# The last tile's second half of the down projection in two pieces of 256 columns, and the final scaling shared by ScalarE and VectorE

## The chip, the cores and the metric

One Trainium2 chip, all 8 cores, each on its own share of the batch with no exchange between them. The metric is the device time in microseconds of the slowest core, median over runs. Each core has TensorE (matmuls), VectorE, ScalarE, GpSimd and SyncE (which here only issues transfers), and transfers run on 16 engines of their own.

## The reference, cut to what matters

```python
def rmsnorm(x, g):
    y = x32 * lax.rsqrt(jnp.mean(x32 * x32, axis=-1, keepdims=True) + NORM_EPS)
    return (y * g.astype(jnp.float32)).astype(x.dtype)

    # mixing half of the layer: retention and short convolution, output projection, residual
    x = x + jnp.concatenate([o_ret, o_conv.astype(x.dtype)], axis=-1) @ w_out
    h2 = rmsnorm(x, norm2_g)
    x = x + (jax.nn.silu(h2 @ w_gate) * (h2 @ w_up)) @ w_down
    # after the layer
    y_prompt = rmsnorm(hp, norm_f_g)
    y_sample = rmsnorm(hs, norm_f_g)
```

The rows are 1024 wide. A core has one prompt of 2048 tokens and 128 sample tokens, 2176 rows, that is 17 tiles of 128 rows. The hidden width of the feed-forward is 2816, 22 chunks of 128. What matters here is the last line of work of the last tile: down projection, residual, sum of squares, reciprocal root, scaling by row factor and by gain, store.

## The kernel before, in words

The order of the work is written out by hand in a table of letters (`_work`, from line 52 on). Every engine walks the same list `WORK` and does its own part of each step; semaphores connect them. Mixing comes first, then the feed-forward in ten passes over groups of three or four tiles: passes 0 to 4 use the first 8 hidden chunks (`wdnA`), passes 5 to 9 the other 14 (`wdnB`). The last pass, 9, has the tiles 14, 15 and 16; tile 16 (the sample tokens) is `CLOSING`, the one that ends last.

The steps of the last pass that concern us:

- **D** (TensorE line 652, VectorE line 995): one bank of the down projection, 128 rows by 512 columns, 14 matmuls into one of four banks, and VectorE's add of it to the residual tile `xr`. `dstep` says which tile and which half step k is.
- **E** (ScalarE lines 665 and 783, GpSimd lines 1039, 1041 and 1107 to 1112): the sum of squares with ScalarE, then epsilon and the power -0.5 with GpSimd, which gives `rstd`, one factor for each row. For tile 16 each half is squared alone, and GpSimd adds the two sums.
- **U** (VectorE line 1002, SyncE lines 1270 to 1274): `xr` times `rstd` times the gain `gfb`, and the store to `y`. For tile 16 VectorE scales the halves one after the other, and SyncE stores each alone. SyncE takes a U step four places later in the list than the other engines.

`filled` and `drained` are the waits for a full and for an emptied bank, `settle` is an engine's wait for its own earlier results. In the last pass the list reads, in the order of time: the two halves of tile 14 and the first of tile 15, E of 14, the second of 15, U of 14, the first half of 16, E of 15, the second half of 16, U of 15, E of 16, U of 16.

Of the kernel before, what the change touches and what calls it, by code (L numbers as in the profile page):

```python
# [8 lines left out]
AF = mybir.ActivationFunctionType  # L9
ALU = mybir.AluOpType  # L10

D = 1024
# [54 lines left out]
def _work():  # L67
    text = FIRST
    for g in (1, 2):
        text += (MIDDLE.replace("n", str(g)).replace("m", str(g + 1)).replace("o", str(g - 1))  # L70
                 .format("S4" if g == 1 else "", "R0.34" if g == 1 else "", "C4" if g == 1 else ""))
    text += LAST + DRAIN + FIRST_PASS
    for g in range(5, 10):
        n = len(PASSES[g])
        if g == 5:
            text += "F5*4 I5*4 F5*%d " % (2 * NFB - 20)
        else:
            text += "F%d*2 U%d F%d*%d I%d*%d F%d*8 " % (g, g - 1, g, 2 * NFB - 10, g, n, g)
        text += "D%d*2 " % g + "D{0} E{0} D{0} U{0} ".format(g) * (n - 1) + "E%d " % g
    text += "U9"  # L80
    count, out = {}, []
    for word in text.split():
        name, _, times = word.partition("*")
        if "." in name:
            out.append((name[0], int(name[1]), 5 * int(name[3]) + int(name[4])))
            continue
        for _ in range(int(times or 1)):
            k = count.get(name, 0)
            count[name] = k + 1
            out.append((name[0], int(name[1]), k))  # L90
    return out
# [20 lines left out]

def dstep(g, k):
    return (k % 4, k // 4) if g == 0 else (k // 2, k % 2)


# [112 lines left out]
def build_program():  # L229
# [42 lines left out]
    with ExitStack() as st:  # L272
# [11 lines left out]
        mhalf = sb(st, "mhalf", [4])  # L284
        ss = sb(st, "ss", [3 * NT + 1])
        ms = sb(st, "ms", [3 * NT])
# [109 lines left out]

        qk_done, vblk_done, gn_done, pool_own = sem("qk_done"), sem("vblk_done"), sem("gn_done"), sem("pool_own")
        rs_done = [sem("rsx_done"), sem("rsh_done"), sem("rsy_done")]

# [70 lines left out]
        def tensor_program(pe):  # L470
# [35 lines left out]
            for stage, g, k in WORK:  # L506
# [135 lines left out]
                elif stage == "D":  # L642
                    s, half = dstep(g, k)
                    f0, f1 = ffn_range(g)
                    wd = wdnA if g < 5 else wdnB
                    if g in (0, 5):
                        pe.wait_ge(wdn_in[2 * (g // 5) + half], 16)
                    bk, done = bank_for(("d", g, s, half))
                    for fc in range(f0, f1):
                        if k == 0 and fc in (f0, f1 - 2, f1 - 1):  # L650
                            drained(pe, ("f", g, max(fc, f1 - 3), 1))
                        ins = pe.matmul(bk[:, :], lhsT=aT[:, a_slot(g, fc), s * 128:(s + 1) * 128],  # L652
                                        rhs=wd[:, fc - f0, half * 512:(half + 1) * 512], start=(fc == f0), stop=(fc == f1 - 1))
                    ins.then_inc(done, 1)


        def scalar_program(act):
# [24 lines left out]
            for stage, g, k in WORK:  # L682
# [91 lines left out]
                elif stage == "E":  # L774
                    t = T[k]
                    drained(act, ("d", g, k, 0))
                    if t == CLOSING:
                        act.wait_ge(*prior.pop())
                        for half in range(2):
                            drained(act, ("d", g, k, half))  # L780
                            part = slice(half * 512, (half + 1) * 512)
                            c = 2 * NT + t if half == 0 else 3 * NT
                            act.activation(out=junk[:, part], in_=xr[k][:, part], func=AF.Square, scale=1.0 / 32.0,
                                           accum_out=ss[:, c:c + 1]).then_inc(sq_done[2], 1)
                    else:
                        drained(act, ("d", g, k, 1))
                        square(2, EO[t], t, xr[k][:, :])


        def vector_program(dve):  # L790
# [45 lines left out]
            for stage, g, k in WORK:  # L836
# [153 lines left out]
                elif stage == "D":  # L990
                    s, half = dstep(g, k)
                    bk = filled(dve, ("d", g, s, half))
                    dve.wait_ge(xb_in[s], 16 * IO[g, s])
                    part = xr[s][:, half * 512:(half + 1) * 512]
                    dve.tensor_tensor(out=part, in0=bk[:, :], in1=part, op=ALU.add).then_inc(free_sem(("d", g, s, half)), 1)  # L995
                elif stage == "U":
# [3 lines left out]
                    c = 2 * NT + t  # L1000
                    for part in (slice(0, 512), slice(512, 1024)) if t == CLOSING else (slice(0, 1024),):
                        dve.scalar_tensor_tensor(out=xr[k][:, part], in0=xr[k][:, part], scalar=rstd[:, c:c + 1],
                                                 in1=gfb[:, part], op0=ALU.mult, op1=ALU.mult).then_inc(y_done, 1)


        def gpsimd_program(pool):
# [54 lines left out]
            for stage, g, k in WORK:  # L1061
# [42 lines left out]
                elif stage == "E" and T[k] == CLOSING:  # L1104
# [4 lines left out]
                    pool.wait_ge(sq_done[2], NT + 1)  # L1109
                    mark(pool.tensor_tensor(out=ms[:, c:c + 1], in0=ms[:, c:c + 1], in1=ss[:, 3 * NT:3 * NT + 1], op=ALU.add))  # L1110
                    settle()
                    pool.tensor_tensor(out=rstd[:, c:c + 1], in0=ms[:, c:c + 1], in1=mhalf[:, 0:1],
# [23 lines left out]
        def sync_program(sp):  # L1136
# [97 lines left out]
            def soon(stage, g, k):  # L1234
# [31 lines left out]
                elif stage == "U":  # L1266
                    t = T[k]
                    sp.wait_ge(y_done, EO[t] + 1)
                    if t == CLOSING:
                        sp.dma_start(out=y_d[t * 128:(t + 1) * 128, 0:512], in_=xr[k][:, 0:512]).then_inc(y_out[k], 16)  # L1270
                        sp.wait_ge(y_done, EO[t] + 2)
                        sp.dma_start(out=y_d[t * 128:(t + 1) * 128, 512:1024], in_=xr[k][:, 512:1024]).then_inc(y_out[k], 16)
                    else:
# [21 lines left out]
            for s in range(4):  # L1295
                sp.wait_ge(y_out[s], 16 * (sum(s < len(T) for T in FFN) + int(s == FFN[-1].index(CLOSING))))
            for q in (cvp_out, cvs_out, rp_out):
# [55 lines left out]
```

## Time and profile before

| | us |
|---|---|
| median of 3 runs | 840.38 (840.20 to 841.74) |
| the profiled execution | 840.42 |
| its span, slowest core (6) | 838.4 |
| the other cores' spans | 834.3 to 838.0 |
| TensorE busy | 805.6 (96%) |
| VectorE busy | 369.4 (44%) |
| ScalarE busy | 202.9 (24%) |
| GpSimd busy | 176.5 (21%) |

The span runs from the first to the last instruction of a core; the execution takes about 2 us more than the span of the slowest one. Busy shares are averages over the whole span. Times in the rows below count from the start of the span of core 6. The granted clock of TensorE is given as a share of 2.4 GHz.

### The profile page before, as it was taken

How to read it: one execution, taken by the hardware profiler on the slowest of the kernel's cores; microseconds unless marked ns; L12 is line 12 of the kernel's file. 1: busy time of each engine (PE TensorE's matmuls, PEld its weight loads, DVE VectorE, ACT ScalarE, POOL GpSimd, SP SyncE). 2: the span in 40 equal slices, each digit the busy share in tenths (PEclk: the TensorE clock that was granted, in tenths of full speed). 3: DMA queues.
4: the chain of work that ended last, by engine and by line, in shares of the span. 5: the costliest groups of instructions: out<-in, count | busy, mean ns of one | idle time of the engine just before them, and what ended most of it. 6: DMA issues, size and time to landing. Idle time of an engine off the chain costs nothing.

```text
span 838.4 us, 13539 instructions; the slowest of 8 cores (834.3 to 838.4 us)
## 1 busy us (share of the span) xinstructions
PE 805.6 (96%) x4381; PEld 414.7 (49%) x4436; DVE 369.4 (44%) x700; ACT 202.9 (24%) x428; POOL 176.5 (21%) x288
## 2 busy tenths in 40 slices
PE   3999999999999999999999999999999999999996
PEld 1455555455555454444455554444444465564552
DVE  1545886976785587432323322222312421422323
ACT  4166234233322323121010010111211211111211
POOL 3452254534532535100120100000000100100001
PEclk9999999999999999999999999999999999999999
DMA  8999857756857879999799895660310130310401
GB/s 193 166 187 229 176 109 200 201 149 152 222 151 118 174 180 212 192 211 181 159 185 241 115 209 167 89 201 19 127 56 1 56 122 1 112 40 26 126 1 75
DMA packets 118056, 115.91 MB, mean 138 GB/s; under 512 B 45091, under 2 KB 99875, under 8 KB 117990
## 3 DMA queue, kind: packets, MB, share of 16 engines
q1 hardware_dynamic: 75158, 74.95, 33.3%
q0 software_dynamic: 37936, 26.74, 24.8%
q10 hardware_dynamic: 4896, 13.37, 4.7%
q8 instruction: 38, 0.62, 0.3%
q14 instruction: 28, 0.23, 0.1%
HBM read 95.84 MB, written 35.72 MB: 157 GB/s over the span
## 4 chain that ended last, share of the span: by engine, by line
PE 87%; DVE 5%; issue 3%; DMA 2%; POOL 1%; ACT 1%; DVEq 0%; ACTq 0%; POOLq 0%
PE pb L480 63%; PE pb L652 19%; DMA w_in<-w_in 2%; PE pb L606 1%; DVE Ccp L830 1%; PE pT L497 1%; DVE hb L982 1%; DVE u L905 1%; DVE oT L821 0%; DVE Ccp L827 0%; PE pb L488 0%; POOL grstd L1053 0%; PE pS L567 0%; PE pO L577 0%; PE pI L583 0%
## 5 line engine op out<-in xcount | busy, mean ns | idle before, releaser
L480 PE MATMUL pb<-h2T,gu 128*128 128x384 bf16 (+1 forms) x1760 | 326.2, 347 | 0.0
L480 PEld LDWEIGHTS pb<-h2T,gu 128*128 128x128 bf16 x1760 | 172.1, 98 | 151.9
L988 DVE TENSOR_TENSOR aT<-pb,sgg 128x384 bf16<-128x384 f32 (+1 forms) x110 | 67.2, 611 | 229.6 <-PE pb L480 228.9
L773 ACT ACTIVATE sgg<-pb 128x384 bf16<-128x384 f32 (+1 forms) x110 | 58.6, 532 | 314.4 <-PE pb L480 311.7
L480 PE MATMUL pb<-h1T,w_in 128*128 128x512 bf16 x498 | 117.8, 383 | 1.2 <-DVE xr L974 0.4
L652 PE MATMUL pb<-wdnB,aT 128*128 128x512 bf16 x464 | 102.1, 379 | 0.6
L480 PE MATMUL pb<-w_in,h1T 128*128 128x512 bf16 x373 | 90.3, 387 | 7.6 <-DMA w_in<-w_in 4.8
L995 DVE TENSOR_TENSOR xr<-pb,xr 128x512 f32<-128x512 f32 x68 | 47.0, 692 | 107.6 <-PE pb L652 107.6
L1039 POOL TENSOR_SCALAR ms<-ss 128x1 f32<-128x1 f32 x50 | 11.7, 234 | 386.0 <-ACT junk L665 385.5
L480 PEld LDWEIGHTS pb<-h1T,w_in 128*128 128x128 bf16 x512 | 49.2, 99 | 57.0 <-issue 3.7
L652 PEld LDWEIGHTS pb<-wdnB,aT 128*128 128x128 bf16 x476 | 46.6, 98 | 55.9
L665 ACT ACTIVATE junk<-xr 128x1024 bf16<-128x1024 f32 x35 | 37.0, 1058 | 143.8 <-DVE xr L995 93.0
L480 PEld LDWEIGHTS pb<-w_in,h1T 128*128 128x128 bf16 x384 | 37.3, 99 | 52.3 <-issue 12.8
L652 PE MATMUL pb<-wdnA,aT 128*128 128x512 bf16 x265 | 58.3, 379 | 0.4
L480 PE MATMUL pb<-w_out,oT 128*128 128x512 bf16 x249 | 57.8, 379 | 0.6 <-issue 0.3
L1083 POOL TENSOR_TENSOR qk_tok<-ra,rm 128x256 bf16<-128x256 f32 x34 | 30.4, 893 | 61.0 <-DVE rm L869 60.9
L652 PEld LDWEIGHTS pb<-wdnA,aT 128*128 128x128 bf16 x272 | 26.6, 98 | 31.8
L480 PEld LDWEIGHTS pb<-w_out,oT 128*128 128x128 bf16 x256 | 24.6, 98 | 28.5 <-issue 0.4
L678 ACT ACTIVATE on<-pO,gnmr,grstd 128x128 bf16<-128x128 f32 x68 | 25.6, 460 | 38.2 <-POOL gnmr L1055 19.3
L974 DVE TENSOR_TENSOR xr<-pb,xr 128x512 f32<-128x512 f32 x34 | 23.4, 689 | 23.1 <-PE pb L480 21.7
L867 DVE TENSOR_TENSOR ra<-pb,cs_sb 128x512 f32<-128x512 f32 x34 | 23.4, 688 | 19.4 <-PE pb L480 11.9
L1041 POOL TENSOR_TENSOR rstd<-ms,mhalf 128x1 f32<-128x1 f32 x50 | 28.5, 569 | 7.4 <-POOL ms L1039 0.2
(115 smaller groups left out, 586.1 us busy)
## 6 DMA issues: line engine op xcount, KB each, us to landing
xr<-x_s SPq DMA_DIRECT2D x34, 512.0 KB, 7.4
xr<-x SPq DMA_DIRECT2D x19, 512.0 KB, 5.2
x_s<-xr ACTq DMA_DIRECT2D x17, 512.0 KB, 5.6
x_s<-xr SPq DMA_DIRECT2D x17, 512.0 KB, 3.9
y<-xr SPq DMA_DIRECT2D x16, 512.0 KB, 2.6
xin<-x SPq DMA_DIRECT2D x14, 512.0 KB, 6.3
w_in<-w_in POOLq DMA_DIRECT2D x7, 1024.0 KB, 26.3
gu<-w_gate POOLq DMA_DIRECT2D x11, 512.0 KB, 9.6
```

The costliest lines, as they stand in the source:

```text
L480: ins = pe.matmul(bk[:, 0:N], lhsT=lhsT, rhs=rhs, start=(i == 0), stop=(i == len(chunks) - 1))
L652: ins = pe.matmul(bk[:, :], lhsT=aT[:, a_slot(g, fc), s * 128:(s + 1) * 128], rhs=wd[:, fc - f0, half * 512:(half + 1) * 512], start=(fc = ...
L665: act.activation(out=junk[:, :], in_=src, func=AF.Square, scale=1.0 / 32.0, accum_out=ss[:, c:c + 1]).then_inc(sq_done[kind], 1)
L678: ins = act.activation(out=on[:, h * 128:(h + 1) * 128], in_=pO[:, h, :], func=AF.Identity, scale=grstd[:, h:h + 1], bias=gnmr[:, h:h + 1])
L773: act.activation(out=sgg[n % 2][:, 0:N], in_=bk[:, 0:N], func=AF.Silu).then_inc(free_sem(("f", g, fc, 0)), 1)
L867: dve.tensor_tensor(out=ra[i % 2][:, :].rearrange("p (h t d) -> p h t d", h=4, t=2), in0=ps4, in1=cos, op=ALU.mult)
L974: dve.tensor_tensor(out=part, in0=bk[:, :], in1=part, op=ALU.add).then_inc(free_sem(("o", t, half)), 1)
L988: dve.tensor_tensor(out=aT[:, a_slot(g, fc), 0:N], in0=bk[:, 0:N], in1=sgg[FO[g, fc] % 2][:, 0:N], op=ALU.mult).then_inc(free_sem(("f", g, ...
L995: dve.tensor_tensor(out=part, in0=bk[:, :], in1=part, op=ALU.add).then_inc(free_sem(("d", g, s, half)), 1)
L1039: mark(pool.tensor_scalar(out=ms[:, c:c + 1], in0=ss[:, c:c + 1], scalar1=EPS, scalar2=None, op0=ALU.add))
L1041: pool.tensor_tensor(out=rstd[:, c:c + 1], in0=ms[:, c:c + 1], in1=mhalf[:, 0:1], op=ALU.pow).then_inc(rs_done[kind], 1)
L1083: pool.tensor_tensor(out=dst[:, :, 0, :], in0=ra4[:, :, 0, :], in1=rm4[:, :, 0, :], op=ALU.subtract)
```

## The change

The second half of tile 16's down projection (columns 512 to 1023) is no longer one bank of 512 columns but two pieces of 256. Each piece has its own 14 matmuls, its own bank, its own add, its own square and its own sum, so GpSimd adds three partial sums. Behind each of the two adds VectorE multiplies the piece by the gain into another tile, `xr[3]`. When `rstd` is there, ScalarE multiplies these 512 columns by it and issues their store itself; VectorE scales columns 0 to 511 as before, and SyncE stores them. U of tile 15 now stands ahead of the two pieces in the list. The tile of the sums `ss` has one column more.

```diff
-        text += "D%d*2 " % g + "D{0} E{0} D{0} U{0} ".format(g) * (n - 1) + "E%d " % g
-    text += "U9"
+        if g < 9:
+            text += "D%d*2 " % g + "D{0} E{0} D{0} U{0} ".format(g) * (n - 1) + "E%d " % g
+    text += "D9*3 E9 D9 U9 D9 E9 U9 D9*2 E9 U9"
...
 def dstep(g, k):
+    if g == 9 and k == 6:
+        return 2, 2
     return (k % 4, k // 4) if g == 0 else (k // 2, k % 2)
+
+def dcols(g, s, part):
+    if g == 9 and s == 2:
+        return (slice(0, 512), slice(512, 768), slice(768, 1024))[part]
+    return slice(part * 512, (part + 1) * 512)
...
-                        ins = pe.matmul(bk[:, :], lhsT=aT[:, a_slot(g, fc), s * 128:(s + 1) * 128],
-                                        rhs=wd[:, fc - f0, half * 512:(half + 1) * 512], start=(fc == f0), stop=(fc == f1 - 1))
+                        ins = pe.matmul(bk[:, 0:part.stop - part.start], lhsT=aT[:, a_slot(g, fc), s * 128:(s + 1) * 128],
+                                        rhs=wd[:, fc - f0, part], start=(fc == f0), stop=(fc == f1 - 1))
...
-                        for half in range(2):
+                        for half in range(3):
                             drained(act, ("d", g, k, half))
-                            part = slice(half * 512, (half + 1) * 512)
-                            c = 2 * NT + t if half == 0 else 3 * NT
+                            part = dcols(g, k, half)
+                            c = 2 * NT + t if half == 0 else 3 * NT + half - 1
...
+                elif stage == "U" and T[k] == CLOSING:
+                    c = 2 * NT + CLOSING
+                    act.wait_ge(last_done, 2)
+                    act.wait_ge(rs_done[2], NT)
+                    act.activation(out=xr[3][:, 512:1024], in_=xr[3][:, 512:1024], func=AF.Copy,
+                                   scale=rstd[:, c:c + 1]).then_inc(last_done, 1)
+                    act.wait_ge(last_done, 3)
+                    act.dma_start(out=y_d[CLOSING * 128:(CLOSING + 1) * 128, 512:1024], in_=xr[3][:, 512:1024]).then_inc(y_out[3], 16)
...
-                    part = xr[s][:, half * 512:(half + 1) * 512]
-                    dve.tensor_tensor(out=part, in0=bk[:, :], in1=part, op=ALU.add).then_inc(free_sem(("d", g, s, half)), 1)
+                    c = dcols(g, s, half)
+                    part = xr[s][:, c]
+                    dve.tensor_tensor(out=part, in0=bk[:, 0:c.stop - c.start], in1=part, op=ALU.add
+                                      ).then_inc(free_sem(("d", g, s, half)), 1)
+                    if g == 9 and s == 2 and half:
+                        drained(dve, ("d", g, s, half))
+                        dve.tensor_tensor(out=xr[3][:, c], in0=part, in1=gfb[:, c], op=ALU.mult).then_inc(last_done, 1)
...
-                    for part in (slice(0, 512), slice(512, 1024)) if t == CLOSING else (slice(0, 1024),):
-                        dve.scalar_tensor_tensor(out=xr[k][:, part], in0=xr[k][:, part], scalar=rstd[:, c:c + 1],
-                                                 in1=gfb[:, part], op0=ALU.mult, op1=ALU.mult).then_inc(y_done, 1)
+                    part = slice(0, 1024)
+                    if t == CLOSING:
+                        part = slice(0, 512)
+                    dve.scalar_tensor_tensor(out=xr[k][:, part], in0=xr[k][:, part], scalar=rstd[:, c:c + 1],
+                                             in1=gfb[:, part], op0=ALU.mult, op1=ALU.mult).then_inc(y_done, 1)
...
+                    settle()
+                    pool.wait_ge(sq_done[2], NT + 2)
+                    mark(pool.tensor_tensor(out=ms[:, c:c + 1], in0=ms[:, c:c + 1], in1=ss[:, 3 * NT + 1:3 * NT + 2], op=ALU.add))
...
-                        sp.wait_ge(y_done, EO[t] + 2)
-                        sp.dma_start(out=y_d[t * 128:(t + 1) * 128, 512:1024], in_=xr[k][:, 512:1024]).then_inc(y_out[k], 16)
```

The end of VectorE's instructions before, from the adds of tile 14 and the first half of tile 15 on. `xr<-pb,xr` is the add of a bank to the residual, `xr<-xr,rstd,gfb_sb` the scaling:

```order
L995 TENSOR_TENSOR xr<-pb,xr 128x512 x4
L1002 SCALAR_TENSOR_TENSOR xr<-xr,rstd,gfb_sb 128x1024
L995 TENSOR_TENSOR xr<-pb,xr 128x512 x2
L1002 SCALAR_TENSOR_TENSOR xr<-xr,rstd,gfb_sb 128x1024
L1002 SCALAR_TENSOR_TENSOR xr<-xr,rstd,gfb_sb 128x512 x2
L272 UNCONDITIONAL_BRANCH
```

And now:

```order
L1016 TENSOR_TENSOR xr<-pb,xr 128x512 x4
L1029 SCALAR_TENSOR_TENSOR xr<-xr,rstd,gfb_sb 128x1024
L1016 TENSOR_TENSOR xr<-pb,xr 128x512
L1029 SCALAR_TENSOR_TENSOR xr<-xr,rstd,gfb_sb 128x1024
L1016 TENSOR_TENSOR xr<-pb,xr 128x256
L1020 TENSOR_TENSOR xr<-xr,gfb_sb 128x256
L1016 TENSOR_TENSOR xr<-pb,xr 128x256
L1020 TENSOR_TENSOR xr<-xr,gfb_sb 128x256
L1029 SCALAR_TENSOR_TENSOR xr<-xr,rstd,gfb_sb 128x512
L282 UNCONDITIONAL_BRANCH
```

The scaling of tile 15 (the second row of 128x1024) stood behind both halves of tile 16 and stands between the first half and the first piece now. The pieces have an add and a multiply by the gain each, and one scaling of 512 columns is left.

The end of ScalarE's instructions before, from the squares of pass 8 on (`junk,ss<-xr` is a square with its sum, `sgg<-pb` the activation of the gate in pass 9):

```order
L665 ACTIVATE junk,ss<-xr 128x1024 x3
L773 ACTIVATE sgg<-pb 128x384 x14
L665 ACTIVATE junk,ss<-xr 128x1024 x2
L783 ACTIVATE junk,ss<-xr 128x512 x2
L272 UNCONDITIONAL_BRANCH
```

And now:

```order
L677 ACTIVATE junk,ss<-xr 128x1024 x3
L785 ACTIVATE sgg<-pb 128x384 x14
L677 ACTIVATE junk,ss<-xr 128x1024 x2
L795 ACTIVATE junk,ss<-xr 128x512
L795 ACTIVATE junk,ss<-xr 128x256 x2
L804 ACTIVATE xr<-xr,rstd 128x512
L807 DMA y<-xr 128x512
L282 UNCONDITIONAL_BRANCH
```

The square of tile 16's second half is two squares of 256 columns, and behind them there are a scaling of 512 columns and its store, the first that ScalarE issues since the mixing.

## Rows read from the trace of the kernel before

**Rows 1.** The page: its head, and the chain of waits by engine.
```profile
span 838.4 us, 13539 instructions; the slowest of 8 cores (834.3 to 838.4 us)
...
PE 87%; DVE 5%; issue 3%; DMA 2%; POOL 1%; ACT 1%; DVEq 0%; ACTq 0%; POOLq 0%
```

**Rows 2.** Timeline of core 6: start, duration, instruction, [idle before <-releaser].
```profile
827.28 6.38 SPq L1274 DMA_DIRECT2D y<-xr  x2
...
827.83 0.57 POOL L1041 TENSOR_TENSOR rstd<-ms,mhalf 128x1 f32<-128x1 f32 x1
828.34 0.69 DVE L995 TENSOR_TENSOR xr<-pb,xr 128x512 f32<-128x512 f32 x1 [1.14 <-PE pb L652]
...
831.36 0.69 DVE L995 TENSOR_TENSOR xr<-pb,xr 128x512 f32<-128x512 f32 x1 [2.33 <-PE pb L652]
...
832.14 0.63 ACT L783 ACTIVATE junk<-xr 128x512 bf16<-128x512 f32 x1 [2.19 <-DVE xr L995]
...
833.01 0.28 POOL L1110 TENSOR_TENSOR ms<-ms,ss 128x1 f32<-128x1 f32 x1 [2.68 <-ACT junk L783]
833.43 0.57 POOL L1112 TENSOR_TENSOR rstd<-ms,mhalf 128x1 f32<-128x1 f32 x1
834.10 1.41 DVE L1002 SCALAR_TENSOR_TENSOR xr<-xr,rstd,gfb_sb 128x512 f32<-128x512 f32 x2 [0.86 <-POOL rstd L1112]
834.93 0.33 SPq L1270 DMA_DIRECT2D y<-xr  x1
835.59 0.33 SPq L1272 DMA_DIRECT2D y<-xr  x1
```

**Rows 3.** Groups by shape (busy us, mean ns); last, line 488 alone in one stretch.
```profile
L995 DVE TENSOR_TENSOR xr<-pb,xr 128x512 f32<-128x512 f32 x68 | 47.0, 692 | 107.6 <-PE pb L652 107.6
L652 PEld LDWEIGHTS pb<-wdnB,aT 128*128 128x128 bf16 x476 | 46.6, 98 | 55.9
...
L665 ACT ACTIVATE junk<-xr 128x1024 bf16<-128x1024 f32 x35 | 37.0, 1058 | 143.8 <-DVE xr L995 93.0 <-DVE xr L974 45.4 <-DMA xr<-x 5.1
...
L1002 DVE SCALAR_TENSOR_TENSOR xr<-xr,rstd,gfb_sb 128x1024 f32<-128x1024 f32 x16 | 20.4, 1277 | 0.3
L707 ACT ACTIVATE v_tok<-pb,sig_sb 128x128 bf16<-128x128 f32 x68 | 19.5, 375 | 35.0 <-PE pb L480 34.9
...
L488 PE MATMUL pb<-h1s,w_in 128*128 128x128 bf16 x128 | 7.8, 219 | 0.0
...
L1002 DVE SCALAR_TENSOR_TENSOR xr<-xr,rstd,gfb_sb 128x512 f32<-128x512 f32 x2 | 1.4, 748 | 0.9 <-POOL rstd L1112 0.9
...
L783 ACT ACTIVATE junk<-xr 128x512 bf16<-128x512 f32 x2 | 1.3, 630 | 4.1 <-DVE xr L995 4.1
...
L738 ACT ACTIVATE ra<-pI 128x128 f32<-128x128 f32 x4 | 0.8, 272 | 0.0
...
71.00:77.00 6.00, 1.95 (x32) 1.83 (x32) 1.00 1.05 267
```

**Rows 4.** Stretches: length, busy PE PEld DVE ACT POOL, clock, DMA share, GB/s.
```profile
828.60:831.60 3.00, 2.58 (x12) 0.98 (x10) 0.67 (x2) 0.72 (x2) 0.22 (x1) 1.00 0.26 107
835.50:836.00 0.50, 0.00 (x0) 0.00 (x0) 0.02 (x1) 0.00 (x0) 0.00 (x0) 0.50 0.43 164
836.00:836.50 0.50, 0.00 (x0) 0.00 (x0) 0.00 (x0) 0.00 (x0) 0.00 (x0) 0.50 1.03 385
836.50:837.00 0.50, 0.00 (x0) 0.00 (x0) 0.00 (x0) 0.00 (x0) 0.00 (x0) 0.50 0.98 389
837.00:837.50 0.50, 0.00 (x0) 0.00 (x0) 0.00 (x0) 0.00 (x0) 0.00 (x0) 0.50 0.29 111
```

**Rows 5.** Stores by stretch: us to landing; last, those that ScalarE issued at line 766.
```profile
y<-xr SPq DMA_DIRECT2D x2, 512.0 KB, 2.7
...
y<-xr SPq DMA_DIRECT2D x1, 256.0 KB, 2.0
...
DMA to landing us min/median/max: 2.0/4.8/9.7
```

More of the change, by code:

```diff
@@ L284, in build_program @@
         mhalf = sb(st, "mhalf", [4])
-        ss = sb(st, "ss", [3 * NT + 1])
+        ss = sb(st, "ss", [3 * NT + 2])
         ms = sb(st, "ms", [3 * NT])
@@ L397, in build_program @@
         qk_done, vblk_done, gn_done, pool_own = sem("qk_done"), sem("vblk_done"), sem("gn_done"), sem("pool_own")
+        last_done = sem("last_done")
         rs_done = [sem("rsx_done"), sem("rsh_done"), sem("rsy_done")]
@@ L645, in tensor_program @@
                     wd = wdnA if g < 5 else wdnB
+                    part = dcols(g, s, half)
                     if g in (0, 5):
@@ L1295, in sync_program @@
             for s in range(4):
-                sp.wait_ge(y_out[s], 16 * (sum(s < len(T) for T in FFN) + int(s == FFN[-1].index(CLOSING))))
+                sp.wait_ge(y_out[s], 16 * (sum(s < len(T) for T in FFN) + int(s == 3)))
             for q in (cvp_out, cvs_out, rp_out):
```

## The prediction

> **What bounds the kernel now.** I read the page first. The span is 838.4 us on core 6, and 87% of the chain that ended last is TensorE [rows 1]. The end of the kernel is different, so next I read the timeline of its last 11 us in order of time [rows 2]. The reader should see one single-file chain there. TensorE finishes the last bank of 512 columns, and VectorE adds it to the residual at 831.36. ScalarE squares that half at 832.14, GpSimd adds the two partial sums at 833.01 and raises to the power at 833.43. VectorE scales the first half from 834.10 and then the second, and SyncE issues the two stores at 834.93 and 835.59. Nothing else is left to run beside this chain, so a step in it that gets shorter should show in full, unless something later takes it back. The last view is the transfer traffic of this stretch [rows 4, 5], because the chain ends in a store and not in an instruction.
>
> **The layout and the rest of the kernel.** The change touches nothing ahead of the last 16 us. The additional column of the sums' tile is absorbed by the alignment of the tile behind it (32 bytes, so every later tile keeps its address); I cost the rest at nothing.
>
> **TensorE: 14 matmuls of 512 columns become 28 of 256.** The columns are the same; the weight loads double. The adds at 828.34 and 831.36 are 3.02 us apart [rows 2], so one matmul of 512 columns takes 216 ns, 213 ns of it its columns at 2.4 GHz (the granted clock is 1.00 in the stretch to 831.6, in which TensorE ends [rows 4]). How a shorter matmul with its own weight load runs is shown by the 32 of 128 columns at line 488, the nearest form: 1.95 us in all with a weight load for each, and 219 ns is one matmul's whole length [rows 3], so (1.95 - 0.22) / 31 = 56 ns each, which is 53 ns of columns and 2.5 ns more. The weight load is hidden even under 53 ns. So 256 columns should take 107 + 2.5 = 109 ns, and 28 of them 3.06 us: **+0.03 us**. It cannot be below 0. The upper bound, weight loads that are not hidden, is a rival below.
>
> **VectorE's last add is half as wide.** The only pair of widths of one operation on these tiles is line 1002: 1277 ns for 1024 columns and 748 ns for 512 [rows 3], 1.03 ns a column. The add takes 692 ns, so 256 columns less should give 0.43 us: **-0.27 us**. Bounds: nothing gained if it were all fixed cost, 0.35 us if it were all columns.
>
> **ScalarE's last square is half as wide.** 1058 ns for 1024 columns and 630 ns for 512 [rows 3], 0.84 ns a column: **-0.21 us**, bounds 0 and 0.32. GpSimd's add and power behind it stay what they are (833.01 to 834.00).
>
> **What is added beside the chain.** VectorE: the scaling of tile 15 (1.28 us) is moved ahead of the piece for columns 512 to 767. Its factor is ready at 827.83 + 0.57 = 828.40 [rows 2], so it starts right behind the add of 828.34, at about 829.0, and ends at 830.3. That piece is full at about 828.3 + 1.53 = 829.85 and waits 0.4 us for VectorE; its add (0.43 us) runs to about 830.7, and the new multiply by the gain (as wide, and with a handover of 0.1 us ahead of it) to about 831.2. The last piece is full at 831.39. The slack is about 0.2 us; were it gone, the last add would be late by what is missing, one for one, and ScalarE, GpSimd and both stores with it. ScalarE squares the piece from 830.8 to 831.4 with its readout and is free 0.4 us before the last add ends (831.8); GpSimd adds its sum by 831.7, 0.9 us before the last sum is due. The second multiply runs from 831.85 to 832.3 while GpSimd works. So all these cost nothing by themselves. In SyncE's queue tile 15's store leaves at about 830.3 and no longer at 833.3 (the second of the pair that the row of 827.28 merges): its data is through 3 us before the last stores begin.
>
> **The two halves at the same time.** Before, VectorE does both halves and the second store leaves 0.66 us after the first. Now ScalarE multiplies the second half by the row factor. This exact instruction is not in the trace. The square of 512 columns takes 630 ns, and a factor read per row adds about 100 ns (375 against 272 ns at 128 columns, lines 707 and 738 [rows 3]), so about 0.73 us, with 0.63 and 0.83 as bounds: as good as VectorE's 0.75. Both stores leave about 0.83 us after the power, the second 0.66 us earlier than by VectorE alone. Is that worth 0.66 us? The traffic says no [rows 4]. Data of the first store begins at about 835.79 (164 GB/s over the half microsecond is 82 KB, 0.21 us at 385 GB/s), 0.86 us after its issue, and from there to 837.14 the transfer engines are busy without a gap (1.03 and 0.98), carrying 0.52 MB at 385 to 389 GB/s. The second store already queues right behind the first. Two issued together have the same 0.52 MB to move from the same start, so the last byte depends on the first issue alone: **0.00 us**. The landings say the same [rows 5]: a store of 256 KB lands 2.0 us after its issue, one of 512 KB 2.7 us. Before: 835.59 + 2.0 = 837.59. After: 834.48 + 2.7 = 837.18. That is 0.41 us less, where the traffic's way gives the 0.45 us of the chain. The bounds of this term are 0 and -0.66. ScalarE's queue as the issuer is not a worry of its own: at its best a 256 KB store from there lands in 2.0 us, too [rows 5], and it may leave up to 0.66 us behind SyncE's before the last byte moves.
>
> The Trainium skill, "DMA: Bandwidth & Descriptors", section "Issuing engines are not separate DMA queues", says that transfers started by different engines end up on the same 16 transfer engines, and that starting them from several at once saves only the time to start them. By that rule the sum stays at 0.45 us; without it 0.66 us more would be due, the rival of two free transfers. The busy shares of 1.03 and 0.98 agree with it.
>
> **The sum.** +0.03 - 0.27 - 0.21 + 0.00 = -0.45 us. The profiled execution took 840.42 us (838.4 of span and 2.0 around it), which is 0.04 above the median of the three runs, 840.38. So 840.38 - 0.45 = **839.9 us**. With all bounds in favour it is 0.35 + 0.32 + 0.66 = 1.3 us less (839.1), with all against nothing less or a little more (840.4).
>
> **The rivals.**
> *The second store is worth its 0.66 us.* The two issuers' transfers run side by side faster than one behind the other. Then -0.45 - 0.66 = -1.11, 839.3 us. For it: a store of 256 KB lands in 2.0 us [rows 5], with its own data only. Against it: no gap in the traffic between the two.
> *The gain is spent.* ScalarE's half comes late: its instruction waits on two semaphores, then its store waits on its own result. To eat the 0.45 us its store must leave 0.66 + 0.45 = 1.1 us behind SyncE's, or the slack of 0.2 us on VectorE be overrun by 0.45. 840.4 us. For it: four more handovers of unknown price. Against it: handovers in the rows take 0.08 to 0.14 us.
> *Weight loads come out from under the short matmuls (the slower side).* Place: the 28 matmuls of 256 columns. A weight load takes 98 ns, and the columns of one matmul now cover 107 ns of it, not 213. If each load had to be waited for, a pair would take 205 ns instead of 109, 28 x 0.096 = +2.7 us: 840.4 - 0.45 + 2.7 = 842.6 us. It makes the kernel slower by over 0.2% from a spacing of about 109 + (1.7 + 0.45) / 28 = 185 ns on. Against it: the 56 ns of line 488.
> *The change doesn't do what it says.* In the order of instructions it does: the pieces, the moved scaling and ScalarE's store are there, and I give this no chance of its own.
>
> **How the numbers follow.** A measurement of this kernel can tell about 0.2%, 1.7 us, from no change. Forecast (839.9): 0.64. Second store worth its time (839.3): 0.12. Gain spent (840.4): 0.12. Weight loads (842.6): 0.04. There remains 0.08 for a shift in the other 822 us that no row shows, half of it each way. The first three lie within 0.2%, so faster 0.05, same 0.86, slower 0.09 (0.04 + 0.04, and a little from the gain spent). The range 838.9 to 841.1 holds the first three with their bounds and the spread of an undisturbed pair of runs (840.20 and 840.38); what lies outside it is the weight loads and most of the shifts.
>
> **What would show each step.** In the timeline after: the last add about 3.05 us behind the add of columns 0 to 511, 0.43 us long; the last square about 0.42 us long; from the start of the last add to GpSimd's last sum 1.17 us where it was 1.65. Tile 15's scaling between the two adds, and the first gain multiply ended before the last bank is full. Both stores issued within 0.2 us of each other, and then one unbroken block of traffic of about 1.36 us; the landing of the later store at 2.6 to 2.7 us, not 2.0. I am wrong in the size if the later store lands in 2.0 to 2.1 us, and wrong in the sign if the last two banks take longer than 3.1 us or if VectorE is still multiplying when the last bank is full.

## The result and the profile after

The changed kernel takes 839.67 us (median of 22 runs) against 840.72 us for the kernel before in the same sessions (22 runs). The ratio is 0.9986, with a 95% interval from 0.9980 to 0.9993. So the kernel is 1.2 us faster, with 0.6 to 1.7 us inside the interval. The profiled execution took 839.70 us and its slowest core's span is 838.2 us. In this section and the next, comparisons leave out executions in which one die was slowed down as a whole.

The timeline of the slowest core (4), in the columns of [rows 2]:

```profile
828.24 0.69 DVE L1016 TENSOR_TENSOR xr<-pb,xr 128x512 f32<-128x512 f32 x1 [1.14 <-PE pb L664]
828.85 1.27 DVE L1029 SCALAR_TENSOR_TENSOR xr<-xr,rstd,gfb_sb 128x1024 f32<-128x1024 f32 x1
...
830.04 0.42 DVE L1016 TENSOR_TENSOR xr<-pb,xr 128x256 f32<-128x256 f32 x1
...
830.56 0.43 DVE L1020 TENSOR_TENSOR xr<-xr,gfb_sb 128x256 f32<-128x256 f32 x1
...
831.29 0.42 DVE L1016 TENSOR_TENSOR xr<-pb,xr 128x256 f32<-128x256 f32 x1 [0.31 <-PE pb L664]
831.81 0.42 ACT L795 ACTIVATE junk<-xr 128x256 bf16<-128x256 f32 x1 [0.76 <-DVE xr L1016]
...
832.47 0.19 POOL L1140 TENSOR_TENSOR ms<-ms,ss 128x1 f32<-128x1 f32 x1 [1.07 <-ACT junk L795]
832.80 0.57 POOL L1142 TENSOR_TENSOR rstd<-ms,mhalf 128x1 f32<-128x1 f32 x1
833.46 0.72 ACT L804 ACTIVATE xr<-xr,rstd 128x512 f32<-128x512 f32 x1 [1.14 <-POOL rstd L1142]
833.47 0.75 DVE L1029 SCALAR_TENSOR_TENSOR xr<-xr,rstd,gfb_sb 128x512 f32<-128x512 f32 x1 [1.22 <-POOL rstd L1142]
834.26 0.36 ACTq L807 DMA_DIRECT2D y<-xr  x1
834.29 0.33 SPq L1300 DMA_DIRECT2D y<-xr  x1
```

The last add waits for TensorE (0.31 us of idle time before it), not for VectorE's own queue. It is 0.42 us long and stands 3.05 us behind the add of the first half. Scaling and stores of both halves go side by side. Compared with [rows 2], one row changed that the change does not touch: GpSimd's add of the last sum takes 0.19 us where it took 0.28.

The traffic behind it, in the columns of [rows 4], and the two landings in the columns of [rows 5]:

```profile
835.00:835.50 0.50, 0.00 (x0) 0.00 (x0) 0.00 (x0) 0.00 (x0) 0.00 (x0) 0.50 0.70 274
835.50:836.00 0.50, 0.00 (x0) 0.00 (x0) 0.00 (x0) 0.00 (x0) 0.00 (x0) 0.50 1.01 389
836.00:836.50 0.50, 0.00 (x0) 0.00 (x0) 0.00 (x0) 0.00 (x0) 0.00 (x0) 0.50 0.96 369
836.50:837.00 0.50, 0.00 (x0) 0.00 (x0) 0.00 (x0) 0.00 (x0) 0.00 (x0) 0.50 0.07 17
```

```profile
y<-xr ACTq DMA_DIRECT2D x1, 256.0 KB, 2.9
y<-xr SPq DMA_DIRECT2D x1, 256.0 KB, 3.1
```

It is one block again, begun about 0.85 us after the issue and about 1.4 us long, with both stores in it. The stores leave almost together, and counted from its issue each takes 0.8 to 1.1 us longer to land than a store did before. Core 4 is the worst of the eight: over all of them the later store lands 2.73 to 3.08 us after its issue, 2.88 in the median. The additional time is not in the block. From the first packet of the last two stores to the end of their last one it is 1.55 us (median of 8 cores; 1.57 before). From there to the end of the span it is 1.31 us, where it was 1.21.

To compare kernels whose cores start the last tile at different times, I read from here on three stretches on each of the 8 cores and take the median: from the start of the last add to the first of the last stores, from there to the end of the span, and their sum. Before they are 3.57, 3.56 and 7.14 us (the sum from 7.04 to 7.36); after 2.96, 3.74 and 6.70 us (6.56 to 6.91). The sum is 0.44 us shorter. The last two banks cost 0.03 us more in front of it, so the end of the kernel comes 0.41 us earlier. That is less than the 1.2 us of the timing, and below its interval. The rest shows in a number that no row of the trace holds: the execution's time less the span of its slowest core. It was 1.98 us in 31 runs of the kernel before (1.89 to 2.03) and 1.56 us in 20 runs of the changed one (1.50 to 1.60). The two sets do not touch. I had carried "2.0 around it" over unchanged.

### The profile page after: what moved, and what is told of

The parts are those of the page before. It is cut to its first block, busy times and chain, and to the rows that moved or that the text cites. A ratio compares the mean times of both kernels' runs of the same rounds, so it can differ in the third digit from the quotient of the medians.

```text
span 838.2 us, 13583 instructions; the slowest of 8 cores (835.3 to 838.2 us)
## 1 busy us (share of the span) xinstructions
PE 804.1 (96%) x4395; PEld 415.7 (50%) x4450; DVE 370.8 (44%) x702; ACT 203.7 (24%) x431; POOL 175.4 (21%) x289
## 4 chain that ended last, share of the span: by engine, by line
PE 86%; DVE 5%; issue 3%; DMA 3%; POOL 1%; ACT 1%; DVEq 0%; ACTq 0%; POOLq 0%
PE pb L491 62%; PE pb L664 19%; DMA w_in<-w_in 3%; PE pb L617 1%; DVE Ccp L850 1%; PE pT L508 1%; DVE hb L1002 1%; DVE u L925 1%; POOL grstd L1080 0%; DVE oT L841 0%; DVE Ccp L847 0%; PE pb L499 0%; PE pO L588 0%; PE pS L578 0%; ACT on L690 0%
## 5 line engine op out<-in xcount | busy, mean ns | idle before, releaser
L664 PE MATMUL pb<-wdnB,aT 128*128 128x512 bf16 (+1 forms) x478 | 102.1, 373 | 0.6
L1016 DVE TENSOR_TENSOR xr<-pb,xr 128x512 f32<-128x512 f32 (+1 forms) x69 | 47.2, 684 | 105.5 <-PE pb L664 105.5
L994 DVE TENSOR_TENSOR xr<-pb,xr 128x512 f32<-128x512 f32 x34 | 23.4, 690 | 22.9 <-PE pb L491 22.0
```

Of the source, the lines that this page charges most:

```text
L664: ins = pe.matmul(bk[:, 0:part.stop - part.start], lhsT=aT[:, a_slot(g, fc), s * 128:(s + 1) * 128], rhs=wd[:, fc - f0, part], start=(fc = ...
L1016: dve.tensor_tensor(out=part, in0=bk[:, 0:c.stop - c.start], in1=part, op=ALU.add).then_inc(free_sem(("d", g, s, half)), 1)
```

## The experiments

All were compared with runs of the kernel before on the same chip. This table has what was measured; "outside" is execution less span, median of the runs.

| | ratio to before (95%) | add to 1st store | 1st store to end | sum | outside |
|---|---|---|---|---|---|
| before | 1 | 3.57 | 3.56 | 7.14 | 1.98 |
| changed | 0.9986 (0.9980 to 0.9993) | 2.96 | 3.74 | 6.70 | 1.56 |
| e1 pieces only | 0.9991 (0.9981 to 1.0000) | 3.00 | 3.49 | 6.49 | 1.54 |
| e2 split scaling only | 1.0000 (0.9990 to 1.0010) | 3.45 | 3.69 | 7.13 | 1.95 |
| e3 tile 15 late | 1.0001 (0.9992 to 1.0010) | 3.80 | 4.02 | 7.83 | 1.52 |
| e4 both stores by SyncE | 0.9984 (0.9975 to 0.9994) | 3.00 | 3.56 | 6.56 | 1.54 |
| e5 no second store | 0.9975 (0.9965 to 0.9986) | 3.00 | 2.81 | 5.81 | 1.52 |
| e6 before, TensorE's stream longer | 1.0004 (0.9991 to 1.0018) | 3.57 | 3.55 | 7.11 | 1.95 |
| e7 tile 15 early only | 1.0005 (0.9992 to 1.0018) | 3.48 | 3.50 | 6.98 | 1.98 |
| e8 before, GpSimd's stream longer | 0.9987 (0.9972 to 1.0002) | 3.57 | 3.73 | 7.31 | 1.57 |
| e9 quarters | 0.9985 (0.9973 to 0.9996) | 2.73 | 3.85 | 6.59 | 1.55 |
| e10 before, VectorE's stream longer | 1.0001 (0.9987 to 1.0015) | 3.57 | 3.51 | 7.09 | 1.96 |
| e11 quarters, all by SyncE | 0.9998 (0.9974 to 1.0022) | 2.73 | 3.72 | 6.45 | 1.57 |

### The pieces alone, and the split scaling alone

e1 keeps the pieces and the order of the changed kernel, and gives scaling and stores back to VectorE and SyncE:

```diff
-                    if g == 9 and s == 2 and half:
-                        drained(dve, ("d", g, s, half))
-                        dve.tensor_tensor(out=xr[3][:, c], in0=part, in1=gfb[:, c], op=ALU.mult).then_inc(last_done, 1)
...
-                    part = slice(0, 1024)
-                    if t == CLOSING:
-                        part = slice(0, 512)
+                    for part in (slice(0, 512), slice(512, 1024)) if t == CLOSING else (slice(0, 1024),):
...
-                elif stage == "U" and T[k] == CLOSING:
-                    c = 2 * NT + CLOSING
-                    act.wait_ge(last_done, 2)
...
```

> The two pieces of 256 columns and the earlier scaling of tile 15 as in the changed kernel; VectorE scales both halves of tile 16 one after the other and SyncE stores both, as before. Read on all 8 cores, median: from the start of the last add to the end of the span (7.13 us before, 6.70 us after). Theory P (the narrower last add and square are the gain, the two stores share the transfer engines): first store 2.96 us behind the last add, the second 0.66 us later, it lands 2.1 us after its issue, so the end at 3.62 + 2.9 = 6.5 us, no worse than the changed kernel. Rival S (issuing the stores together is worth 0.66 us): 7.2 us or more. Of the time outside the span (2.0 us before, 1.5 to 1.6 after): 2.0 if it goes with ScalarE's store, 1.5 if it goes with the pieces.

e2 keeps ScalarE's scaling and store and the order, and leaves the second half one bank:

```diff
-    text += "D9*3 E9 D9 U9 D9 E9 U9 D9*2 E9 U9"
+    text += "D9*3 E9 D9 U9 D9 E9 U9 D9 E9 U9"
...
-    if g == 9 and s == 2:
-        return (slice(0, 512), slice(512, 768), slice(768, 1024))[part]
```

> The second half stays one bank of 512 columns with one square; ScalarE scales and stores it, VectorE and SyncE do the first half, and tile 15's scaling stands ahead of the last bank. Theory P: stores leave 3.57 us behind the last add, together, and the later lands 2.9 us after: end at 3.57 + 3.7 = 7.3 us, 0.1 to 0.2 us worse than the 7.13 of before. Rival S: the second store 0.66 us earlier and landing in 2.1 us, end at 6.5 us. Outside the span: 1.5 if it goes with ScalarE's store, 2.0 if it goes with the pieces.

e1's tail is 6.49 us, 0.21 us shorter than that of the changed kernel, though its second store leaves 0.66 us after the first. e2's is 7.13 us, that of the kernel before, though its second store leaves 0.04 us behind the first and not 0.66. The landing of each of e1's stores (both print the same line), and then those of e2:

```profile
y<-xr SPq DMA_DIRECT2D x1, 256.0 KB, 2.0
```

```profile
y<-xr ACTq DMA_DIRECT2D x1, 256.0 KB, 2.8
y<-xr SPq DMA_DIRECT2D x1, 256.0 KB, 2.9
```

What the second store gains by leaving early it loses by landing late. (e2 is 0.17 us better than theory P had it: 0.12 of this is its first store, which leaves 3.45 us behind the last add and not 3.57; e7 shows why below.) So the gain in the tail comes from the pieces, with the moved scaling of tile 15 (e7 has the two apart), and ScalarE's help gives none. The rival S is out: it wanted 7.2 us of e1 and 6.5 us of e2. The tail and the time outside the span go different ways here, too: e1 has 1.54 us outside, e2 1.95.

### Whether the transfer engines are the limit

e5 leaves the store of columns 512 to 1023 of tile 16 out, so that part of the result is not written:

```diff
-                    act.wait_ge(last_done, 3)
-                    act.dma_start(out=y_d[CLOSING * 128:(CLOSING + 1) * 128, 512:1024], in_=xr[3][:, 512:1024]).then_inc(y_out[3], 16)
```

> The changed kernel without the store of tile 16's columns 512 to 1023 (they are scaled but not written). Read on 8 cores, median, from the last add's start to the end of the span (6.70 us in the changed kernel). Theory P (the two stores share transfer engines that are busy without a gap): half the bytes take 0.7 us less and the one store lands 2.1 us after its issue, end at 2.96 + 2.9 = 5.9 us. Rival S (two stores side by side cost what one costs): 6.6 to 6.7 us. Outside the span 1.55 us.

```profile
835.70 0.33 SPq L1298 DMA_DIRECT2D y<-xr  x1
```

```profile
y<-xr SPq DMA_DIRECT2D x1, 256.0 KB, 2.0
```

Alone, the same store lands in 2.0 us. The tail is 5.81 us, 0.89 us shorter than with two stores side by side and 0.68 us shorter than with two one behind the other (e1). Half of 1.36 us of traffic is 0.68.

e4 leaves ScalarE its scaling but gives its store to SyncE:

```diff
-                    act.wait_ge(last_done, 3)
-                    act.dma_start(out=y_d[CLOSING * 128:(CLOSING + 1) * 128, 512:1024], in_=xr[3][:, 512:1024]).then_inc(y_out[3], 16)
...
+                        sp.wait_ge(last_done, 3)
+                        sp.dma_start(out=y_d[t * 128:(t + 1) * 128, 512:1024], in_=xr[3][:, 512:1024]).then_inc(y_out[3], 16)
```

> The changed kernel, but SyncE issues both stores of tile 16, the second as soon as ScalarE's half is ready. Theory P: the second leaves about 0.35 us behind the first, in time for the transfer engines, so the end is that of the changed kernel, 6.6 to 6.7 us from the last add. If ScalarE's own queue is what makes the landings 0.2 us longer after, 6.5 us. Rival S: 0.3 us worse than the changed kernel, 7.0 us. Outside the span: 2.0 if it goes with a store from ScalarE at the end.

The second store leaves 0.42 us behind the first, and from the first to the end it takes 3.56 us, as before the change, where two issuers take 3.74 (3.69 in e2). So two stores interleaved from two queues end about 0.15 us later than the same two in one queue, in this place. This is a difference of medians over the 8 cores, whose values overlap a little (3.60 to 3.94 in the changed kernel, 3.43 to 3.65 in e4). The block of data is 1.55 us long in both; of the time behind it there is 1.31 us with two issuers (in e2, too) and 1.20 with one. Whether it is the second queue or the interleaving was not separated.

### Tile 15's scaling, GpSimd's small add and tile 15's store

e3 is the changed kernel with tile 15's scaling behind the pieces:

```diff
-    text += "D9*3 E9 D9 U9 D9 E9 U9 D9*2 E9 U9"
+    text += "D9*3 E9 D9 U9 D9 E9 D9*2 U9 E9 U9"
```

> The changed kernel with one difference: the scaling of tile 15 stands behind the two pieces again, so VectorE does it while GpSimd makes the last factor, and tile 15's store of 512 KB leaves about 0.7 us ahead of the last two. The last two stores themselves are issued at most 0.1 us later than in the changed kernel. Theory P (16 transfer engines at about 390 GB/s are the limit): the last data wait for tile 15's, which end 0.6 us after the last two would have begun: end at 7.3 us from the last add. Rival (transfers side by side cost nothing): 6.7 to 6.8 us.

The tail became 7.83 us, longer than both theories said. The timeline of its core 0:

```profile
832.52 1.28 DVE L1029 SCALAR_TENSOR_TENSOR xr<-xr,rstd,gfb_sb 128x1024 f32<-128x1024 f32 x1
832.82 1.03 POOL L1140 TENSOR_TENSOR ms<-ms,ss 128x1 f32<-128x1 f32 x1 [1.33 <-ACT junk L795]
833.88 0.34 SPq L1302 DMA_DIRECT2D y<-xr  x1
833.99 0.57 POOL L1142 TENSOR_TENSOR rstd<-ms,mhalf 128x1 f32<-128x1 f32 x1
834.66 0.72 ACT L804 ACTIVATE xr<-xr,rstd 128x512 f32<-128x512 f32 x1 [1.98 <-POOL rstd L1142]
```

GpSimd's add of one column takes 1.03 us, and ends at 833.85, 0.05 us after VectorE's scaling of 1024 columns. The add did not finish while VectorE streamed, on any of the 8 cores. That moves the stores 0.84 us back (3.80 instead of 2.96). The Trainium skill, "SBUF — State Buffer", section "SBUF: two separate sides", describes it: VectorE, in an instruction that reads two operands from SBUF, and GpSimd share a pair of ports as an exclusive lock, and the later one stands still for the whole instruction of the other. This trace agrees, with 1.03 us against 0.19 for the same add.

The remaining 0.28 us (4.02 against 3.74) lie behind the issue. My expectation had only this part: it put it at 0.6 us, a wait of the last two stores behind tile 15's 512 KB, because it had the stores leave 0.8 us earlier. The traffic shows no such wait, in the columns of [rows 4]:

```profile
835.50:836.00 0.50, 0.00 (x0) 0.00 (x0) 0.00 (x0) 0.00 (x0) 0.00 (x0) 0.50 0.98 401
836.00:836.50 0.50, 0.00 (x0) 0.00 (x0) 0.00 (x0) 0.00 (x0) 0.00 (x0) 0.50 0.38 139
836.50:837.00 0.50, 0.00 (x0) 0.00 (x0) 0.00 (x0) 0.00 (x0) 0.00 (x0) 0.50 1.01 393
```

Between tile 15's data and the last two stores' there is a pause, and the last data begin 0.90 us after their issue, where it was 0.85. The last block itself is longer, 1.79 us against 1.55 (medians of 8 cores). What lengthens it was not tested; a candidate comes with e8 below.

That explains the 0.28 us of the kernel before. Its timeline has tile 15's scaling here:

```profile
831.97 1.28 DVE L1002 SCALAR_TENSOR_TENSOR xr<-xr,rstd,gfb_sb 128x1024 f32<-128x1024 f32 x1
```

It ran until 833.25, and the add ended at 833.29 [rows 2]. The add takes 0.28 us on all 8 cores of the kernel before, and of e6, e8 and e10, which keep that order. e7 tests it, as the kernel before with nothing but that scaling moved:

```diff
+        if g < 9:
+            text += "D%d*2 " % g + "D{0} E{0} D{0} U{0} ".format(g) * (n - 1) + "E%d " % g
+    text += "D9*3 E9 D9 U9 D9 E9 U9 D9 E9 U9"
```

> The kernel before with only tile 15's scaling moved ahead of tile 16's second half, which stays one bank, squared, scaled and stored as before. Theory H (GpSimd's small add cannot end while VectorE streams 1024 columns: 0.28 us before and 0.19 us after the change): the add takes 0.19 us, the first store leaves 3.48 us behind the last add instead of 3.57, end at 7.0 us. Rival (the 0.28 us are something else): 3.57 and 7.13 us. Outside the span 1.98 us.

```profile
835.17 0.19 POOL L1111 TENSOR_TENSOR ms<-ms,ss 128x1 f32<-128x1 f32 x1 [2.68 <-ACT junk L784]
835.50 0.57 POOL L1113 TENSOR_TENSOR rstd<-ms,mhalf 128x1 f32<-128x1 f32 x1
```

The add is 0.19 us (on all 8 cores), the first store leaves at 3.48 us, the tail is 6.98 us (6.95 to 7.04): all as theory H had it. The ratio is too coarse to see 0.15 us.

### The 0.42 us outside the span

All kernels with the pieces have 1.50 to 1.60 us outside, e2 and e7 without them 1.91 us and more. The page's third section shows a difference as well, in the packets of queue 14, which carry instructions; after, and then e10 (which stands for all kernels of 1.9 us or more, and has the same number as the kernel before):

```profile
q14 instruction: 29, 0.24, 0.1%
```

```profile
q14 instruction: 28, 0.23, 0.1%
```

The missing packet is not fetched inside the span. Core 6 of the kernel before, the stretch from 838.4 us, where the span ends, to 840 in 40 slices:

```profile
GB/s 0 0 0 0 0 0 0 0 0 0 0 0 0 0 0 0 0 0 0 0 0 0 0 0 205 0 0 0 0 0 0 0 0 0 0 0 0 0 0 0
...
q14 instruction: 1, 0.01, 1.4%
```

It comes at 839.4 us, 1.0 us after the last instruction, and so (0.9 to 1.0 us) on all 8 cores. In the changed kernel it comes at 833.8 us on core 4, when GpSimd has just finished its power. The pieces lengthen the instruction streams of TensorE, VectorE and GpSimd. I lengthened each alone, in the kernel before, with instructions that nobody waits for:

```diff
+            for _ in range(14):
+                pe.matmul(pS[:, 0, 0:64], lhsT=identb[:, :], rhs=identb[:, 0:64], start=True, stop=True)
```

> The kernel before, and behind its last bank 14 matmuls of 64 columns into a bank that nobody reads: TensorE's instruction stream is as much longer as in the changed kernel, all else is as before. Theory Q (the 0.44 us outside the span hang on where the last block of instructions is fetched, a packet of queue 14 at 838 us or later before and at 832 to 834 us with the pieces, and TensorE's stream decides it): 1.55 us outside the span, the packet earlier, the tail as before (7.13 us), 0.45 us less in all. Rival (the number of instructions on VectorE, ScalarE or GpSimd, or the pieces' own shape): 1.98 us outside as before, no gain.

```diff
+                    for i in range(4):
+                        pool.memset(ms[:, i:i + 1], 0.0)
```

> The kernel before, and behind GpSimd's last power four one-column clears that nobody reads, so that only GpSimd's stream of instructions is longer. TensorE's stream alone left the time outside the span at 1.95 us. If GpSimd's stream decides it: 1.55 us outside the span, and the late packet of instructions (838 us or later) is fetched at 832 to 836 us. If another stream does: 1.97 us. The tail stays at 7.1 us from the last add either way.

```diff
+                    if t == CLOSING:
+                        for i in range(4):
+                            dve.memset(rstd[:, i:i + 1], 0.0)
```

> The kernel before, and behind VectorE's last scaling four one-column clears that nobody reads, so that only VectorE's stream of instructions is longer. If VectorE's stream decides it: 1.55 us outside the span and the late packet of instructions earlier. If another stream does: 1.97 us. The tail stays at 7.1 us from the last add either way.

TensorE's and VectorE's left the time outside at 1.95 and 1.96 us (11 and 7 runs). GpSimd's brought it to 1.57 us (1.50 to 1.59 in 7 runs). The counts in the traces agree. GpSimd has 576 instructions in every kernel with the longer time, 579 in those with the pieces and 580 in e8, while VectorE's and ScalarE's do not part the two groups: e10 has one more of VectorE than e1, and e2 two more of ScalarE, and both keep the longer time. Its traffic in the last stretch, over the whole of the last stores:

```profile
DMA  9899999996205989998989840000000000000000
GB/s 393 360 426 393 393 426 360 426 393 262 66 0 197 410 344 410 344 426 328 459 328 426 344 148 16 33 16 0 0 0 0 0 0 0 0 0 0 0 0 0
...
q1 hardware_dynamic: 422, 1.01, 51.7%
q14 instruction: 1, 0.01, 0.5%
```

The stretch is 835 to 840 us of core 0, whose span ends at 839.5. The first block is tile 15's store, the second the last two, the same pattern as in [rows 4]. The packet of instructions stands alone in the pause between them (the slice of 66 GB/s, 836.25 to 836.38 us), ahead of the last data, and the page counts 29 in all. My theory Q was right in the packet and wrong in the engine. That GpSimd's stream decides is shown; what the core still does with a packet that is fetched behind the end of the span, and whether it is this that costs 0.42 us, no row shows. The Trainium skill, "Runtime: NRT & Kernel Launch", section "Instruction fetch mechanics", says that each engine fetches its instructions in blocks of 256 while it executes, and that crossing into a new block is mostly hidden. A step by one packet is what such blocks would give. By the section a block is 16 KiB; a packet of queue 14 has 8 KB here (0.24 MB in 29), and the last one comes alone. That the crossing is hidden does not hold for the last one here, if it is what makes the 0.42 us.

The ratio of e8, 0.9987, points the same way but its interval reaches 1. Its tail was 0.17 us longer than that of the kernel before (first store to end 3.73 us). The second store landed 2.3 us after its issue instead of 2.1. The time is in the block of the last two stores, 1.70 us against 1.57 before, and not behind it (1.21 us in both). The packet that now stands just ahead of this block takes one of the 16 transfer engines for about 0.4 us (0.5% of 16 engines' 5 us). In e3 it stands among tile 15's data, and there the last block is longer as well. Whether it does this was not tested.

### Getting the first data out earlier

If the end depends on when the transfer engines get their first data, a smaller first piece should pay. e9 has VectorE scale its half in two quarters, each stored alone:

```diff
-                    part = slice(0, 1024)
-                    if t == CLOSING:
-                        part = slice(0, 512)
+                    for part in (slice(0, 256), slice(256, 512)) if t == CLOSING else (slice(0, 1024),):
...
-                        sp.dma_start(out=y_d[t * 128:(t + 1) * 128, 0:512], in_=xr[k][:, 0:512]).then_inc(y_out[k], 16)
+                        sp.dma_start(out=y_d[t * 128:(t + 1) * 128, 0:256], in_=xr[k][:, 0:256]).then_inc(y_out[k], 16)
+                        sp.wait_ge(y_done, EO[t] + 2)
+                        sp.dma_start(out=y_d[t * 128:(t + 1) * 128, 256:512], in_=xr[k][:, 256:512]).then_inc(y_out[k], 16)
```

> The changed kernel, but VectorE scales tile 16's first half in two pieces of 256 columns, each stored by SyncE as soon as it is ready. Theory P: the transfer engines get their first data 0.27 us earlier (a scaling of 256 columns instead of 512) and stay busy for the same 1.36 us, so the end is 0.27 us earlier, 6.4 us from the last add. Rival (more and smaller stores cost more than they save): 6.7 us or more.

e11 is the same with all three stores issued by SyncE, ScalarE's half in the middle:

```diff
+                        sp.wait_ge(last_done, 3)
+                        sp.dma_start(out=y_d[t * 128:(t + 1) * 128, 512:1024], in_=xr[3][:, 512:1024]).then_inc(y_out[3], 16)
+                        sp.wait_ge(y_done, EO[t] + 2)
+                        sp.dma_start(out=y_d[t * 128:(t + 1) * 128, 256:512], in_=xr[k][:, 256:512]).then_inc(y_out[k], 16)
```

> The changed kernel with VectorE's half scaled in two pieces of 256 columns and all three stores issued by SyncE: the first piece, ScalarE's half, the second piece. Theory P with the longer landing put down to ScalarE's queue: first store 2.73 us behind the last add, then 3.56 us to the end as with SyncE alone, 6.3 us, the shortest of all. Rival (the small first store leaves a gap or lengthens the whole, as it may have done when ScalarE issued one of three, 6.59 us): 6.5 us or more.

In e9 the first store leaves 0.23 us earlier than in the changed kernel, in e11 0.27 us earlier than in e4, and in both over half of that is lost again behind it: e9 ends 0.11 us before the changed kernel (6.59), e11 0.11 us before e4 (6.45). The stream of data is drawn out, to 1.63 us in e9 and 1.75 in e11 where it was 1.55 in both kernels without quarters. Both expectations were 0.15 to 0.2 us too good. Against e1, the simplest of all, e11 gains 0.04 us, which is nothing that the spread of the cores (6.37 to 6.68, and 6.44 to 6.83) can tell. So no version that was run is shown to beat the changed kernel in time. e1 and e4 have the shorter tails and ratios within its interval. e11's ratio has an interval of 0.5% and says nothing.

## Why the prediction was right or wrong, point by point

The measured 839.7 us lies near the forecast of 839.9 us, and inside the range. The nearness is in part luck. But the kernel before came out at 840.7 us in the same sessions, so the gain was 1.05 us by the medians, 1.2 us by the ratio, where the sum had 0.45. Its parts:

- **TensorE, +0.03 us.** Right: 3.05 us between the adds where it was 3.02. The rival of the weight loads did not happen.
- **The last add, -0.27, and square, -0.21.** Right: 0.42 and 0.42 us long, and from the start of the last add to GpSimd's last sum 1.18 us (832.47 - 831.29) where 1.17 was forecast.
- **GpSimd's add and power "stay what they are".** Wrong by 0.09 us. The step missed that the 0.28 us of [rows 2] were already a held instruction. e3 and e7 show what holds it. The moved scaling was costed as free; it was worth 0.09 us up to the first store by itself, by a mechanism that the prediction does not have.
- **VectorE's slack.** Of the right sign, a little larger than said: the first gain multiply ended at 830.99, 0.30 us before the last add.
- **Both stores together, 0.00 us.** The mechanism was right, and e1, e2 and e5 show it. The block of data is as long as before and begins as long after the first issue, to 0.05 us. The size was off by 0.18 us to the bad side: 3.74 us from the first store to the end, not 3.56, and most of it comes behind the last data. I took a single store of 512 KB, 2.7 us [rows 5], for two of 256 KB from two queues; the later of these took 2.88 us in the median. By the sign that I had named for the landing (2.6 to 2.7 us) this is a small miss. ("About 0.83 us after the power" was misread, too: 834.93 less 834.10 counts from the start of the scaling [rows 2], and from the end of the power it is 0.93. After the change it is 0.89 and 0.92. The sum does not use it.)
- **The sum of the tail.** -0.41 us measured, -0.45 forecast: two misses that nearly cancel by luck, -0.13 us before the first store (0.09 of GpSimd's add; the first store's own issue is 0.03 earlier as well) and +0.18 behind it.
- **"2.0 around it" stays.** Wrong by 0.42 us. This is the term that made the forecast too small. It goes with the length of GpSimd's stream of instructions, as e8 shows, where nothing but four idle instructions was added. I had put 0.08 on something "that no row shows" and had looked for it inside the span.

Tail and outside give -0.41 - 0.42 = -0.83 us, within the interval of 0.6 to 1.7 us. What remains to the 1.2 us was not found, and the interval does not ask for it.

## What to carry to other kernels

At the end of a kernel, count what is in single file: a narrower last piece pays on every engine of the chain, while a second engine that scales and stores its part in parallel paid nothing here, where the stores queue for the same transfer engines anyway; the price of a store's bytes is read from the traffic, not from when it is issued. A tiny instruction of GpSimd that is longer than its kind may have been held by VectorE, and moving the long VectorE instruction away gives the held time back even where VectorE itself is idle (0.09 us in e7, 0.84 between e3 and the changed kernel). When a change adds or removes instructions, look at the time outside the span too.

## What the runs showed of the hardware that I had not expected

- An add of one column by GpSimd takes 0.19 us alone, 0.28 us when VectorE's scaling of 1024 columns ends 0.24 us into it, and 1.03 us when it starts 0.3 us after that scaling.
- The execution's time less its longest span has two values for this program, 1.98 us and 1.56 us, without overlap in over 80 runs on either side, and four one-column instructions more on GpSimd switch from one to the other.
- Two stores of 256 KB issued within 0.04 us of each other by two engines land 2.6 to 3.1 us after issue, each (8 cores, the changed kernel and e2); issued 0.66 us apart by one engine they land in 2.0 to 2.4 us, with medians of 2.05 to 2.13, and of 2.27 and 2.35 in e8.
- A packet of GpSimd's instructions is fetched 0.9 to 1.0 us after the last instruction of the span in the kernel before, and 3.8 to 4.4 us ahead of its end in the changed one.
